# One MoE layer's down weights move from SyncE's load queue to ScalarE's

## The chip, the cores and the metric

The kernel runs on one core of a Trainium2 chip. The metric is device time in microseconds (us), as the median of several executions. The profile is of one execution. TensorE does the matmuls, VectorE and ScalarE the elementwise work, and SyncE (SP in the rows) issues nearly all DMA loads; ScalarE (ACT) can issue loads too, in a queue of its own.

## The reference

One decoder layer on 256 tokens of width 1024 in float32: a mixer of three kinds of attention, a layer norm, and then a mixture of experts, which is where the change lies. Of the experts this is what counts:

```python
logits = (xt @ router_w + router_b).astype(F32)
top_logit, top_e = lax.top_k(logits, TOP_K)          # 4 of 32 experts for each token
top_w = jax.nn.softmax(top_logit, axis=-1)
...
gu = xb @ w_gu[e] + b_gu[e]                           # 1024 -> 2048
gate = jnp.minimum(gu[:, :D_EXPERT], SWIGLU_LIMIT)
up = jnp.clip(gu[:, D_EXPERT:], -SWIGLU_LIMIT, SWIGLU_LIMIT)
act = gate * jax.nn.sigmoid(SWIGLU_ALPHA * gate) * (up + 1.0)
y = act @ w_dn[e] + b_dn[e]                           # 1024 -> 1024
```

Each expert's result is weighted and added to the rows of its tokens, and a second layer norm follows. The weights of one expert are 8 MB for gate-up and 4 MB for down, 384 MB for all 32.

## The kernel before

The mixer and the router take the first part of the span. From then on TensorE goes through the 32 experts in order, one after another: `gate_up` (8 slices of 128 rows against the expert's tokens, up to 64 of them), the activation on VectorE and ScalarE, transposes, and `down`. Work that belongs to other experts is placed between: gathering the next pair's tokens, and `combine`, which adds finished outputs into four banks that stay open to the end. An even and an odd expert make a pair; the loop runs over pairs.

The weights lie in three slots in the on-chip memory: two for gate-up (even and odd experts) and one for down. Each slot is loaded in four chunks, of 2 MB for gate-up and 1 MB for down, and each chunk has its own semaphore, so `gate_up` and `down` wait chunk by chunk. A chunk of a slot may be loaded again when TensorE has used it: `guc` counts the gate-up chunks used and `dn_used` the down chunks.

An expert with more than 64 tokens has overflow blocks of 32 tokens (`extra_blocks`). Such a block runs between the gate-up and the down of its expert and uses both slots once more; `xguc` and `xdnc` count the chunks that it has used. In this data there are two such blocks. In `extra_act_transposes`, TensorE runs three filler products (`stay_busy`, two matmul instructions each in the rows) while it waits for the activation.

All weight loads are issued by SyncE in one queue, in an order written out by hand. In the loop over pairs, `next_gu` issues the gate-up of expert e+2 as the chunks of gate-up of e are used, and `next_dn` then issues the down of expert e+1 as the chunks of down of e are used. In the last three pairs (`IN_ORDER`) `next_dn` comes ahead of `next_gu`:

```python
with sp.Fori(0, PAIRS - 1 - IN_ORDER) as i:
    for par in range(2):
        count_extra_blocks(2 * i + par)
        next_gu(i, par)
        next_dn(i, par)
with sp.Fori(PAIRS - 1 - IN_ORDER, PAIRS - 1) as i:
    for par in range(2):
        count_extra_blocks(2 * i + par)
        next_dn(i, par)
        next_gu(i, par)
```

ScalarE, for each expert, computes the sigmoid part (`sigmoid`), copies the transposed activations for `down` (`act_columns`), takes its part in overflow blocks, and then copies half of the result out of bank PB[7] (`expert_output`), for which it waits until all four down chunks are used. After the loop, SyncE loads the second layer norm's parameters and stores the output.

Of the kernel before, what the change touches and what calls it, by code (L numbers as in the profile page):

```python
# [13 lines left out]
P = 128  # L14
# [3 lines left out]
KT = D // P  # L18
# [2 lines left out]
N_EXPERTS = 32  # L21
TOP_K = 4
PAIRS = N_EXPERTS // 2
IN_ORDER = 3
SLOTS = 64

XSLOTS = 32
# [3 lines left out]
DN_CHUNKS = 4  # L31
# [26 lines left out]
def hybrid_layer(nc, x, w_in, b_in, pos_k, pos_v, w1_k, w2_k, w1_v, w2_v, g_out, w_out, ln1_g, ln1_b,  # L58
                 router_w, router_b, w_gu, b_gu, w_dn, b_dn, ln2_g, ln2_b, out):
    with ExitStack() as ctx:  # L60
# [3 lines left out]
        def sem(name):  # L64
            return ctx.enter_context(nc.semaphore(name))
# [6 lines left out]
        dn_slot = reg_dn.rearrange("p (k n) -> p k n", k=KT)  # L72
# [154 lines left out]
        sp = [take(768) for _ in range(2)]  # L227
# [23 lines left out]
        PB = [ctx.enter_context(nc.psum_tensor(f"PB{i}", [P, 512], F32)) for i in range(8)]  # L251
# [8 lines left out]
        s = {n: sem("s_" + n) for n in names}  # L260
        s_win = [sem(f"s_win{i}") for i in range(len(W_IN_GROUPS))]
        s_gul = [[sem(f"s_gul{e}{c}") for c in range(GU_CHUNKS)] for e in range(2)]
        s_dnl = [[sem(f"s_dnl{e}{c}") for c in range(DN_CHUNKS)] for e in range(2)]
# [59 lines left out]
        def _(sp_):  # L323
            sp = sp_
# [25 lines left out]
            dn_v = w_dn[0].rearrange("e (h p m) n -> e p h m n", p=P, h=2)  # L350

            def load_gu(i, par, c):
                kk = KT // GU_CHUNKS
                src = gu_v[2 * i + par] if isinstance(i, int) else gu_v[bass.ds(2 * i + par, 1)].rearrange("e p h m n -> (e p) h m n")
                sp.dma_start(gu_slot[par][:, kk * c:kk * c + kk, :], src[:, c // 2, 2 * (c % 2):2 * (c % 2) + 2, :]).then_inc(s_gul[par][c], 16)

            def load_dn(i, par, c):
                kk = KT // DN_CHUNKS
                src = dn_v[2 * i + par] if isinstance(i, int) else dn_v[bass.ds(2 * i + par, 1)].rearrange("e p h m n -> (e p) h m n")
                sp.dma_start(dn_slot[:, kk * c:kk * c + kk, :], src[:, c // 2, 2 * (c % 2):2 * (c % 2) + 2, :]).then_inc(s_dnl[par][c], 16)  # L360

            def count_extra_blocks(e):

                n = sp.value_load(nx[0:1, e:e + 1] if isinstance(e, int) else nx[0:1, bass.ds(e, 1)], min_val=0, max_val=MAX_EXTRA)
                sp.reg_add(xcount, xcount, n)

            def use_by_extra_blocks(c):

                return sp.snap(sp.snap(xcount, min_val=0, max_val=96) * 4 + (c + 1), min_val=1, max_val=4 * 97)
# [32 lines left out]
                load_gu(0, 1, c)  # L402
            sp.wait_ge(s["op"], 12)
            for c in range(DN_CHUNKS):
                load_dn(0, 0, c)
            sp.wait_ge(s["nx_ok"], 1)

            def next_gu(i, par):

                for c in range(GU_CHUNKS):  # L410
                    xc = use_by_extra_blocks(c)
                    sp.wait_ge(s["guc"], i * (2 * GU_CHUNKS) + (par * GU_CHUNKS + c + 1))
                    sp.wait_ge(s["xguc"], xc)
                    load_gu(i + 1, par, c)

            def next_dn(i, par):
                for c in range(DN_CHUNKS):
                    xc = use_by_extra_blocks(c)
                    sp.wait_ge(s["dn_used"], i * (2 * DN_CHUNKS) + (par * DN_CHUNKS + c + 1))
                    sp.wait_ge(s["xdnc"], xc)  # L420
                    load_dn(i + par, 1 - par, c)

            with sp.Fori(0, PAIRS - 1 - IN_ORDER) as i:
                for par in range(2):

                    count_extra_blocks(2 * i + par)
                    next_gu(i, par)
                    next_dn(i, par)


            with sp.Fori(PAIRS - 1 - IN_ORDER, PAIRS - 1) as i:
                for par in range(2):
                    count_extra_blocks(2 * i + par)
                    next_dn(i, par)
                    next_gu(i, par)
            count_extra_blocks(N_EXPERTS - 2)
            next_dn(PAIRS - 1, 0)


            sp.wait_ge(s["guc"], (N_EXPERTS - 1) * GU_CHUNKS)  # L440
# [98 lines left out]
        def _(act):  # L539
# [145 lines left out]
            def extra_slots():  # L685

                act.reg_add(xcount, xcount, 1)
                xc = act.snap(xcount, min_val=1, max_val=96)
                act.wait_ge(s["xga"], xc)
                act.activation(xrows, PB[4][:, 0:256], ACT.Copy).then_inc(s["xgs"], 1)  # L690
                act.wait_ge(s["xgt"], xc)
                act.activation(yx[:, 0:KT * XSLOTS], PB[4][:, 256:512], ACT.Copy).then_inc(s["xxg"], 1)

            def extra_sigmoid():
                act.wait_ge(s["xgok"], act.snap(xcount, min_val=1, max_val=96))
                act.activation(act_x[0:64, :], gt[0:64, :], ACT.Gelu_apprx_sigmoid).then_inc(s["xsig"], 1)

            def extra_act_copy():
                xc = act.snap(xcount, min_val=1, max_val=96)
                act.wait_ge(s["xct"], xc)  # L700
                act.activation(CTx[:, :, :].rearrange("p b t -> p (b t)"), PB[7][:, 0:256], ACT.Copy)\
                   .then_inc(s["xctd"], 1)
                act.wait_ge(s["xat"], xc)
                act.activation(actTx[:, :, :].rearrange("p c s -> p (c s)"), PB[6][:, 0:256], ACT.Copy)\
                   .then_inc(s["xactT"], 1)

            def extra_outputs():
                act.wait_ge(s["xdnc"], act.snap(act.snap(xcount, min_val=0, max_val=96) * 4 + DN_CHUNKS, min_val=1, max_val=4 * 97))
                act.activation(yx, PB[6][:, :], ACT.Copy).then_inc(s["xyd"], 1)  # L709
# [5 lines left out]
            def act_columns(bank, n):  # L715
                act.wait_ge(s["at"], n)
                act.activation(actT[:, :, :].rearrange("p c s -> p (c s)"), PB[bank][:, :], ACT.Copy)\  # L717
                   .then_inc(s["actT"], 1)

            def combine_weights(n):  # L720

                act.wait_ge(s["ct"], n)
                act.wait_ge(s["comb"], n)
                act.activation(CT[:, :, :].rearrange("p b t -> p (b t)"), PB[6][:, 0:256], ACT.Copy)\
                   .then_inc(s["ct_sb"], 1)

            def expert_output(e, n):
                act.wait_ge(s["dn_used"], n * DN_CHUNKS)
                act.activation(ysb[64 * e:64 * e + 64, 1, :], PB[7][64:128, :], ACT.Copy).then_inc(s["ysb_ok"], 1)  # L729

            def extra_blocks(t):
                n = act.value_load(nx[0:1, t:t + 1] if isinstance(t, int) else nx[0:1, bass.ds(t, 1)], min_val=0,
                                   max_val=MAX_EXTRA)
                with act.If(n > 0):
                    with act.Fori(0, n):
                        extra_slots()
                        extra_sigmoid()
                        extra_act_copy()
                        extra_outputs()
                act.nop()  # L740
# [7 lines left out]
            extra_blocks(0)  # L748
            act_columns(5, 1)
            combine_weights(1)  # L750
            expert_output(0, 1)
            with act.Fori(0, PAIRS - 1) as i:
                sigmoid(2 * i + 2)
                slots_to_sbuf(0, 6, 2 * i + 3)
                act_columns(5, 2 * i + 2)
                slots_to_sbuf(1, 4, 2 * i + 4)
                extra_blocks(2 * i + 1)
                expert_output(1, 2 * i + 2)
                sigmoid(2 * i + 3)
                act_columns(5, 2 * i + 3)  # L760
                combine_weights(i + 2)
                extra_blocks(2 * i + 2)
                expert_output(0, 2 * i + 3)

            for b in range(TB):
                for h in range(2):
                    c = slice(512 * h, 512 * h + 512)
# [14 lines left out]
        def _(pe):  # L782
# [6 lines left out]
            def mm(o, l, r, start, stop):  # L789
                return mm_(o, l, r, start=start, stop=stop, skip_group_check=True)  # L790
# [13 lines left out]
            def stay_busy(bank, n):  # L804

                for _ in range(n):
                    mm(bank[:, 0:2 * P], ident, before, True, True)
# [35 lines left out]
            for j in range(16):  # L843
                for kv in range(2):
                    t = kvp[kv][j // 8]
                    c = 36 * (j % 8) + 2 * (j // 8)
# [363 lines left out]
                pe.wait_ge(s["xxg"], xc)  # L1210

            def extra_act_transposes():
                stay_busy(PB[7], 3)
                xc = pe.snap(xcount, min_val=1, max_val=96)
                pe.wait_ge(s["xact"], pe.snap(xc + 1, min_val=2, max_val=97))

                for b in range(TB):
                    ins = tr(PB[7][:, P * b:P * b + P], ohwx[:, b, :], ident)
                ins.then_inc(s["xct"], 1)
                for c in range(4):  # L1220
                    ins = tr(PB[6][:, 64 * c:64 * c + 64], every_fourth(act_x[0:64, :], c), ident[0:64, 0:64])
                ins.then_inc(s["xat"], 1)
# [642 lines left out]
```

## Time and profile before

| | us |
|---|---|
| median of 3 runs (1138.37 to 1143.19) | 1138.51 |
| the profiled execution, whole time | 1143.82 |
| its span, first to last instruction | 1141.7 |
| TensorE matmuls busy | 1073.3 (94%) |
| VectorE busy | 239.8 (21%) |
| ScalarE busy | 151.4 (13%) |
| loads of SyncE's queue (q1), share of 16 DMA engines | 90.2% |
| loads of ScalarE's queue (q10), share of 16 DMA engines | 0.2% |

The profiled execution is one of those near the upper end of the runs. Busy time is not the time that an engine sets: it has to be read stretch by stretch, together with what ended each wait.

### The profile page before, as it was taken

Reading aid. Unit: us, or ns where it says so; the run is one execution under the profiler, and the core shown is the slowest. Engines: PE = TensorE matmul, PEld = TensorE weight load, DVE = VectorE, ACT = ScalarE, POOL = GpSimd, SP = SyncE. Lnnn points to the kernel's source line nnn. Section 1 sums busy time; section 2 is a strip of 40 time slices with the busy share of each in tenths; the row PEclk is TensorE's granted clock in tenths of the full one; section 3 lists DMA queues with packets and bytes.
Section 4 is the critical chain, followed back from the end, with each engine's and each line's share of the span. In section 5 each row is a group of like instructions: output and inputs, shape, how many; then the busy total and the mean of one; then the engine's idle time right before and its main releaser. Section 6 shows DMA issues by size and latency. Waiting matters only on the chain.

```text
span 1141.7 us, 14858 instructions
## 1 busy us (share of the span) xinstructions
PE 1073.3 (94%) x5456; PEld 469.5 (41%) x5457; DVE 239.8 (21%) x736; ACT 151.4 (13%) x316; POOL 21.4 (2%) x50
## 2 busy tenths in 40 slices
PE   7999999988999999999999999999999999999994
PEld 6777654332434343333333333434333334433331
DVE  2354653211111111110111101111111111211113
ACT  2044511110011010100010100101010101111010
POOL 2000210000000000000000000000000000000000
PEclk9999999999899999999999999999999999999997
DMA  9633459969999999999999999999999999999991
GB/s 312 238 136 75 183 203 398 383 285 401 377 428 424 427 427 425 428 424 427 427 425 427 420 374 429 427 427 426 426 427 428 425 424 427 424 429 424 427 423 71
DMA packets 49268, 426.33 MB, mean 373 GB/s; under 512 B 5065, under 2 KB 8954, under 8 KB 16442
## 3 DMA queue, kind: packets, MB, share of 16 engines
q1 hardware_dynamic: 48666, 425.37, 90.2%
q10 hardware_dynamic: 576, 0.61, 0.2%
q8 instruction: 17, 0.28, 0.1%
q14 instruction: 9, 0.07, 0.0%
HBM read 424.91 MB, written 1.05 MB: 373 GB/s over the span
## 4 chain that ended last, share of the span: by engine, by line
PE 65%; DMA 30%; DVE 2%; issue 1%; ACT 1%; SPq 0%; DVEq 0%
PE PB L790 63%; DMA WB<-in_w_down_dram 26%; DMA WB<-in_w_gate_up_dram 3%; PE PB L1165 1%; DMA X<-in_x_dram 0%; PE PB L797 0%; DVE S L1573 0%; PE PB L894 0%; DVE S L1831 0%; DVE S L1607 0%; DVE K L1822 0%; DVE X L1612 0%; PE PB L895 0%; PE PB L896 0%; DVE K L1590 0%
## 5 line engine op out<-in xcount | busy, mean ns | idle before, releaser
L790 PE MATMUL PB<-WB,S 128*64 128x512 f32 (+5 forms) x3456 | 761.2, 595 | 42.8 <-DMA WB<-in_w_down_dram 27.1
L790 PEld LDWEIGHTS PB<-WB,S 128*64 128x64 f32 (+2 forms) x3456 | 259.1, 140 | 523.2 <-issue 453.8
L1708 DVE TENSOR_SCALAR S<-PB 128x512 f32<-128x512 f32 (+1 forms) x34 | 23.5, 691 | 482.8 <-PE PB L790 482.8
L790 PE MATMUL PB<-S 32*64 32x512 f32 (+5 forms) x464 | 107.9, 582 | 1.5 <-ACT S L709 1.4
L713 ACT ACTIVATE S<-S 128x512 f32<-128x512 f32 x32 | 20.2, 630 | 457.4 <-DVE S L1708 457.4
L1750 DVE COPY S<-PB 64x512 f32<-64x512 f32 x31 | 21.2, 683 | 282.0 <-PE PB L790 282.0
L790 PEld LDWEIGHTS PB<-S,X 128*128 128x128 f32 x512 | 59.7, 192 | 12.6 <-issue 12.2
L790 PE MATMUL PB<-S,X 128*128 128x128 f32 x512 | 63.9, 279 | 0.1
L790 PE MATMUL PB<-S,WB 128*128 128x256 f32 (+2 forms) x336 | 62.2, 385 | 0.4 <-ACT S L550 0.4
L790 PEld LDWEIGHTS PB<-S 32*64 32x64 f32 (+5 forms) x464 | 32.9, 146 | 63.6 <-issue 59.4
L790 PEld LDWEIGHTS PB<-S,WB 128*128 128x128 f32 (+1 forms) x336 | 48.2, 175 | 11.9 <-issue 2.0
L729 ACT ACTIVATE S<-PB 64x512 f32<-64x512 f32 x31 | 18.4, 593 | 250.8 <-PE PB L790 250.8
L790 PE MATMUL PB<-WB 128*64 128x128 f32 (+10 forms) x324 | 41.0, 337 | 0.9 <-DVE WB L1817 0.9
L790 PEld LDWEIGHTS PB<-WB 128*64 128x64 f32 (+3 forms) x324 | 27.4, 154 | 14.5 <-issue 9.7
L717 ACT ACTIVATE S<-PB 128x512 f32<-128x512 f32 x32 | 19.1, 597 | 44.7 <-PE PB L1165 44.7
L1712 DVE SCALAR_TENSOR_TENSOR S<-S 128x512 f32<-128x512 f32 (+1 forms) x34 | 23.5, 692 | 6.7 <-ACT S L713 6.6
L1709 DVE TENSOR_SCALAR S<-PB 128x512 f32<-128x512 f32 (+1 forms) x34 | 23.2, 681 | 0.1
L1165 PEld LDWEIGHTS PB<-K,S 128*128 128x128 f32 x128 | 19.2, 205 | 8.0 <-DVE S L1712 4.9
L677 ACT ACTIVATE S<-PB 128x512 f32<-128x512 f32 x32 | 19.1, 597 | 18.0 <-PE PB L790 18.0
L528 POOL TENSOR_TENSOR K<-K 128x1 f32<-128x1 f32 x4 | 3.1, 763 | 970.4 <-DVE K L1825 958.6
L590 ACT ACTIVATE WB<-WB 128x128 f32<-128x128 f32 (+1 forms) x40 | 17.7, 443 | 20.8 <-DVE WB L1465 20.8
L1165 PE MATMUL PB<-K,S 128*128 128x128 f32 x128 | 20.4, 282 | 0.0
(219 smaller groups left out, 339.0 us busy)
## 6 DMA issues: line engine op xcount, KB each, us to landing
WB<-in_w_gate_up_dram SPq DMA_DIRECT2D x128, 2048.0 KB, 24.7
WB<-in_w_down_dram SPq DMA_DIRECT2D x128, 1024.0 KB, 21.0
WB<-in_w_in_dram SPq DMA_DIRECT2D x3, 2048.0 KB, 15.6
WB<-in_w_in_dram SPq DMA_DIRECT2D x1, 2144.0 KB, 10.6
WB<-in_w_in_dram SPq DMA_DIRECT2D x2, 1024.0 KB, 10.9
WB<-in_w_out_dram SPq DMA_DIRECT2D x2, 1024.0 KB, 10.8
WB<-in_w_out_dram SPq DMA_DIRECT2D x1, 2048.0 KB, 7.9
WB<-in_w_in_dram SPq DMA_DIRECT2D x1, 1040.0 KB, 13.0
```

What stands on the lines that cost most here:

```text
L528: pool.tensor_tensor(st[:, o + 2:o + 3], st[:, o + 1:o + 2], half[:, 0:1], ALU.pow).then_inc(s["lnp"], 1)
L590: ins = act.activation(l[:, a:b], l[:, a:b], ACT.Exp, bias=nmx[u % 3][:, c:c + 1], accum_out=sm[u % 3][:, c:c + 1])
L677: act.activation(xg[:, 4 * h:4 * h + 4, :].rearrange("p k s -> p (k s)"), PB[bank][:, :], ACT.Copy)\
L713: act.activation(act_sb, gt, ACT.Gelu_apprx_sigmoid).then_inc(s["sig"], 1)
L717: act.activation(actT[:, :, :].rearrange("p c s -> p (c s)"), PB[bank][:, :], ACT.Copy)\
L729: act.activation(ysb[64 * e:64 * e + 64, 1, :], PB[7][64:128, :], ACT.Copy).then_inc(s["ysb_ok"], 1)
L790: return mm_(o, l, r, start=start, stop=stop, skip_group_check=True)
L1165: ins = tr(PB[5][:, P * c:P * c + P], every_fourth(act_sb, c), ident)
L1708: ts(g, gate, LIMIT, None, ALU.min).then_inc(s[g_ok], 1)
L1709: ts(u, up, LIMIT, -LIMIT, ALU.min, ALU.max).then_inc(s[clip], 1)
L1712: stt(a, u, 1.0, a, ALU.add, ALU.mult).then_inc(s[done], 1)
L1750: cp(ysb[64 * e:64 * e + 64, 0, :], PB[7][0:64, :]).then_inc(s["ysb_dv"], 1)
```

## The change

SyncE keeps the loads of gate-up, and of the first expert's down (`load_first_dn`). All other down loads are issued by ScalarE, in a new function `next_dn` that stands ahead of each `expert_output`: it waits for `dn_used` chunk by chunk and issues the chunk of the next expert. With the down loads gone from SyncE, the second loop with the other order and `IN_ORDER` go too, and so do the waits on `xdnc` ahead of down loads. The three fillers in `extra_act_transposes` are taken out.

```diff
-            def load_dn(i, par, c):
+            def load_first_dn(c):
                 kk = KT // DN_CHUNKS
-                src = dn_v[2 * i + par] if isinstance(i, int) else ...
-                sp.dma_start(dn_slot[:, kk * c:kk * c + kk, :], src[:, c // 2, ...]).then_inc(s_dnl[par][c], 16)
+                sp.dma_start(dn_slot[:, kk * c:kk * c + kk, :], dn_v[0][:, c // 2, ...]).then_inc(s_dnl[0][c], 16)
...
-            def next_dn(i, par):
-                for c in range(DN_CHUNKS):
-                    xc = use_by_extra_blocks(c)
-                    sp.wait_ge(s["dn_used"], i * (2 * DN_CHUNKS) + (par * DN_CHUNKS + c + 1))
-                    sp.wait_ge(s["xdnc"], xc)
-                    load_dn(i + par, 1 - par, c)
-
-            with sp.Fori(0, PAIRS - 1 - IN_ORDER) as i:
+            with sp.Fori(0, PAIRS - 1) as i:
                 for par in range(2):
                     count_extra_blocks(2 * i + par)
                     next_gu(i, par)
-                    next_dn(i, par)
-            with sp.Fori(PAIRS - 1 - IN_ORDER, PAIRS - 1) as i:
-                for par in range(2):
-                    count_extra_blocks(2 * i + par)
-                    next_dn(i, par)
-                    next_gu(i, par)
             count_extra_blocks(N_EXPERTS - 2)
-            next_dn(PAIRS - 1, 0)
...
+            def next_dn(t, par):
+                kk = KT // DN_CHUNKS
+                src = dn_v[t] if isinstance(t, int) else dn_v[bass.ds(t, 1)].rearrange("e p h m n -> (e p) h m n")
+                for c in range(DN_CHUNKS):
+                    act.wait_ge(s["dn_used"], (t - 1) * DN_CHUNKS + (c + 1))
+                    act.dma_start(dn_slot[:, kk * c:kk * c + kk, :], src[:, c // 2, ...]).then_inc(s_dnl[par][c], 16)
...
             combine_weights(1)
+            next_dn(1, 1)
             expert_output(0, 1)
             with act.Fori(0, PAIRS - 1) as i:
...
                 extra_blocks(2 * i + 1)
+                next_dn(2 * i + 2, 0)
                 expert_output(1, 2 * i + 2)
...
                 extra_blocks(2 * i + 2)
+                next_dn(2 * i + 3, 1)
                 expert_output(0, 2 * i + 3)
...
             def extra_act_transposes():
-                stay_busy(PB[7], 3)
```

## Rows read from the trace of the kernel before

**Rows 1.** The page: span, TensorE in tenths and DMA rate of 40 slices, DMA packets.

```profile
span 1141.7 us, 14858 instructions
...
PE   7999999988999999999999999999999999999994
...
GB/s 312 238 136 75 183 203 398 383 285 401 377 428 424 427 427 425 428 424 427 427 425 427 420 374 429 427 427 426 426 427 428 425 424 427 424 429 424 427 423 71
DMA packets 49268, 426.33 MB, mean 373 GB/s; under 512 B 5065, under 2 KB 8954, under 8 KB 16442
```

**Rows 2.** Stretches: from:to, length, each engine's busy us, granted clock, DMA share, GB/s.

```profile
169.00:171.00 2.00, 1.60 (x16) 1.34 (x9) 1.90 (x6) 0.28 (x1) 0.70 (x1) 1.00 1.16 434
...
169.00:175.00 6.00, 4.77 (x38) 3.31 (x30) 5.67 (x14) 1.47 (x3) 1.94 (x2) 1.00 1.05 359
...
230.00:240.00 10.00, 8.21 (x83) 3.27 (x86) 0.00 (x0) 1.96 (x4) 0.00 (x0) 1.00 0.26 85
240.00:300.00 60.00, 53.80 (x251) 19.97 (x243) 7.67 (x20) 4.79 (x9) 0.00 (x0) 0.91 0.97 392
300.00:425.00 125.00, 125.00 (x632) 50.90 (x630) 18.11 (x49) 12.86 (x22) 0.00 (x0) 1.00 1.01 427
425.00:628.00 203.00, 185.83 (x888) 68.22 (x884) 28.65 (x82) 17.85 (x31) 0.00 (x0) 1.00 1.01 426
...
640.00:700.00 60.00, 56.12 (x325) 21.70 (x322) 7.34 (x14) 6.52 (x13) 0.00 (x0) 0.94 0.97 400
...
286.00:288.00 2.00, 2.00 (x6) 0.68 (x4) 0.00 (x0) 0.00 (x0) 0.00 (x0) 0.50 0.98 418
...
1064.00:1070.00 6.00, 4.40 (x20) 1.26 (x20) 0.00 (x0) 0.00 (x0) 0.00 (x0) 1.00 1.02 434
```

**Rows 3.** TensorE in order of time, mid-loop: start us, us, instructions, idle before and releaser.

```profile
451.78 15.67 PE L790 MATMUL PB<-WB,S 128*64 128x512 f32 x72 [0.55 <-DMA WB<-in_w_down_dram]
...
473.94 1.94 PE L790 MATMUL PB<-WB,S 128*64 128x512 f32 x8 [1.23 <-DMA WB<-in_w_down_dram]
...
628.89 15.67 PE L790 MATMUL PB<-WB,S 128*64 128x512 f32 x72 [0.55 <-DMA WB<-in_w_down_dram]
```

**Rows 4.** The chain that ended last, in order of time: start us, us, what.

```profile
365.64 25.43 PE PB L790 x118
...
417.74 7.93 PE PB L790 x40
```

**Rows 5.** TensorE in order of time, the last two experts.

```profile
1069.66 3.65 PE L790 MATMUL PB<-WB,S 128*64 128x512 f32 x16 [1.24 <-DMA WB<-in_w_gate_up_dram]
1074.56 3.65 PE L790 MATMUL PB<-WB,S 128*64 128x512 f32 x16 [1.24 <-DMA WB<-in_w_gate_up_dram]
...
1083.48 10.52 PE L790 MATMUL PB<-WB,S 128*64 128x512 f32 x48
...
1118.29 10.01 PE L790 MATMUL PB<-WB,S 128*64 128x512 f32 x32 [4.23 <-issue]
```

**Rows 6.** SyncE's queue in order of time: start us, us to the last issue, loads.

```profile
656.96 5.47 SPq L355 DMA_DIRECT2D WB<-in_w_gate_up_dram  x4
...
1056.09 5.49 SPq L360 DMA_DIRECT2D WB<-in_w_down_dram  x4
```

**Rows 7.** The line that issues down loads (L360): time from issue to landing.

```profile
DMA to landing us min/median/max: 5.2/21.0/29.8
```

**Rows 8.** One of ScalarE's loads (L658): time of the issue in ns, and landing.

```profile
L658 ACTq DMA_DIRECT2D S<-in_b_gate_up_dram x1: 356/356/356, 166.7 to 166.7; - x1
...
DMA to landing us min/median/max: 7.2/7.2/7.2
```

**Rows 9.** TensorE in order of time, first overflow block: the fillers and the transposes.

```profile
242.27 1.56 PE L790 MATMUL PB<-K 128*128 128x256 f32 x6
...
244.70 0.44 PE L1218 MATMUL PB<-K,S 128*128 128x128 f32 x2 [0.86 <-DVE S L1712]
```

**Rows 10.** TensorE in order of time, after the first expert of the loop.

```profile
285.50 15.07 PE L790 MATMUL PB<-WB,S 128*64 128x512 f32 x55 [4.10 <-issue]
```

More of the change, by code:

```diff
@@ L23 @@
 PAIRS = N_EXPERTS // 2
-IN_ORDER = 3
 SLOTS = 64
@@ L355, in load_gu @@
                 sp.dma_start(gu_slot[par][:, kk * c:kk * c + kk, :], src[:, c // 2, 2 * (c % 2):2 * (c % 2) + 2, :]).then_inc(s_gul[par][c], 16)
-            def load_dn(i, par, c):
+            def load_first_dn(c):
                 kk = KT // DN_CHUNKS
-                src = dn_v[2 * i + par] if isinstance(i, int) else dn_v[bass.ds(2 * i + par, 1)].rearrange("e p h m n -> (e p) h m n")
-                sp.dma_start(dn_slot[:, kk * c:kk * c + kk, :], src[:, c // 2, 2 * (c % 2):2 * (c % 2) + 2, :]).then_inc(s_dnl[par][c], 16)
+                sp.dma_start(dn_slot[:, kk * c:kk * c + kk, :], dn_v[0][:, c // 2, 2 * (c % 2):2 * (c % 2) + 2, :]).then_inc(s_dnl[0][c], 16)
             def count_extra_blocks(e):
@@ L404, in _ @@
             for c in range(DN_CHUNKS):
-                load_dn(0, 0, c)
+                load_first_dn(c)
             sp.wait_ge(s["nx_ok"], 1)
@@ L725, in combine_weights @@
                    .then_inc(s["ct_sb"], 1)
+            dn_v = w_dn[0].rearrange("e (h p m) n -> e p h m n", p=P, h=2)
+            def next_dn(t, par):
[3 more added lines that the diff above has]
+                    act.wait_ge(s["dn_used"], (t - 1) * DN_CHUNKS + (c + 1))
+                    act.dma_start(dn_slot[:, kk * c:kk * c + kk, :], src[:, c // 2, 2 * (c % 2):2 * (c % 2) + 2, :]).then_inc(s_dnl[par][c], 16)
             def expert_output(e, n):
```

## The prediction

> **What bounds the kernel now.** I read the page first. TensorE is busy nearly everywhere and the DMA engines carry about 425 GB/s in most slices after the first quarter, so two things are close to full at once, and the averages do not say which one sets the end [rows 1]. The view by stretches separates them [rows 2]. From 300 us on, the DMA rate is 426 to 427 GB/s both where TensorE is never idle (300 to 425) and where it is (425 to 628). A stretch with a full DMA and a full TensorE is TensorE using up loads that were made ahead; it ends when nothing is ahead any more. From 300 us the loads therefore set the pace, and the only later stretch with slack is 640 to 700 (400 GB/s). Before 300 us it is the other way round: at 230 to 240 the rate is 85 GB/s: TensorE worked on an overflow block, and no slot was free to load into.
>
> Two prices per expert follow. Loads: the last down chunk of one expert lands where TensorE stops waiting, 451.78, and six experts later at 628.89, so one expert's 12 MB take 177.11 / 6 = 29.52 us [rows 3]. Gate-up is two thirds of it (19.68 us, 4.92 a chunk; the waits of the tail show 4.90 [rows 5]) and down one third (9.84, 2.46 a chunk). TensorE: in the stretch without waits two experts take 417.74 - 365.64 = 52.10, so one takes 26.05 [rows 4]. Each expert thus leaves 3.47 us of waiting.
>
> The timeline of TensorE then shows which load the wait falls on. In the middle it is down's, in waits of up to 1.23 us a chunk [rows 3], because down of expert e stands in the queue behind gate-up of e+1. At the end, where the last three pairs are issued down first, it is gate-up of expert 30: its chunk 3 lands at 1074.56 [rows 5]. From there TensorE never waits for a load again, and its own path sets the end. At 1074.56 the loads still to land are down of 30 (issued 1056.09 [rows 6], behind gate-up of 30), gate-up of 31 and down of 31: 39.36 us of transfers, all hidden. That is as much as can be left at this point.
>
> **The change, part by part.** The bytes are the same, and whenever TensorE waits for a load, some load is outstanding. So while the loads set the pace, another order can gain only where the DMA idles (640 to 700), and can win or lose at the end.
>
> *Order at the end.* Now down of 30 is issued in its own queue during down of 29 and moves beside gate-up of 30. Whatever part x of it goes first delays chunk 3 of gate-up by x, and TensorE's path after that chunk is unchanged. I work x out for the steady cycle, with time 0 at chunk 3 of gate-up of e. Down of e starts 1083.48 - 1074.56 = 8.92 later [rows 5]. A down chunk is 8 matmuls of 15.67 / 72 = 0.218 us, 1.74 [rows 3], so the first slot chunk is free at 10.66. The shortest time from issue to landing of a down chunk is 5.2 us [rows 7], 2.7 more than its transfer, so down of e+1 begins to flow at 13.36. Let r be what is left of down of e at time 0. If the engines take one packet from each queue in turn, a gate-up row is one packet of 16 KB and a down row one of 8 KB: the page's 49268 - 16442 = 32826 packets of 8 KB or more are 256 loads of 128 rows, 32768, and a few others [rows 1]. Down then gets a third while both flow. Gate-up of e+1 has 19.68 - (13.36 - r) = 6.32 + r left at 13.36, and half of that goes over in down beside it; so the next r is 9.84 - (6.32 + r) / 2, which settles at r = 4.45, **x = 5.4 us**. Down's remainder lands at 3r = 13.4; TensorE needs its chunk 3 at 8.92 + 5.22 = 14.1, so this just holds. With equal shares in bytes the same working gives r = 1.76, x = 8.1; down first of all gives 9.8; if down gets less than a third it is late, which is a rival below. That the queues alternate at all is seen: a 256 KB load of ScalarE's queue landed in 7.2 us beside a full SP queue [rows 8], but not in what share. I take a third.
>
> The Trainium skill (DMA: Bandwidth & Descriptors, Queues, rings and completion order) says that each DMA engine goes round the queues that have work, a packet from each. By that rule x would be 5.4 too, and equal shares would be unlikely.
>
> *Idle DMA recovered.* 640 to 700 lost 60 x (427 - 400) / 427 = 3.8 us [rows 2]: the queue ran dry during the second overflow block. In the new cycle 19.68 + 4.45 = 24.1 us of loads are outstanding when chunk 3 of gate-up lands. From that chunk (628.89 + 1.74 + 3 x 3.48 = 641.1) to the first reload allowed by the block (656.96 [rows 6]) are 15.9 us, so the queue does not run dry: **-3.8**. If the order stays as it was, 0.
>
> *Fillers.* Six matmuls of 1.56 us each overflow block go. They end at 243.83 and the transposes behind them start at 244.70, held by VectorE [rows 9]; so nothing is gained, and TensorE's pause before the transposes grows from 0.86 to 2.4 us. The clock already falls around there (mean 0.91 in 240 to 300, with a second fall at 286 in it [rows 2]). That second fall, to 0.50 after a pause of 4.10 us, cost 15.07 - 55 x 0.218 = 3.1 us [rows 10], the bound above; 0 the one below. I take **+1.0**, for the first block alone, where TensorE sets the pace of the loads; at the second the loads set it.
>
> *Clock at the end.* Now the 3.47 us of waiting fall together. Gate-up chunks land every 7.4 us at two thirds of the rate, chunk 3 at 29.5; TensorE begins gate-up at 8.92 + 6.96 = 15.9 and would want chunk 3 at 26.3: one wait of 3.2 us. Waits of 1.24 us left the clock at 1.00, pauses of 4.10 and 4.23 brought it to 0.50, the 1.2 GHz level, for some 6 us; the second cost 10.01 - 32 x 0.218 = 3.0 us [rows 2, 5, 10]. 3.2 lies between. In mid-kernel such a fall is hidden, since it uses up waiting; after expert 30's chunk 3 it is on the path. 0 to 3.0, taken at half: **+1.5**.
>
> *Costs at nothing.* ScalarE's issues take 0.36 us [rows 8]; three of four lie under the down matmuls, and the fourth delays its copy of PB[7], which TensorE needs a gate-up later (14 us). The waits that go before them (`dn_used`) are those that `expert_output` behind them has anyway. On SP nothing waits any more behind a down load; as the DMA was full, an earlier issue buys only the 3.8 counted. Dropping the waits on `xdnc` is free, since ScalarE has passed the overflow block.
>
> **Sum:** 5.4 - 3.8 + 1.0 + 1.5 = +4.1 us. The profiled execution's own time is 1143.82 (span 1141.7 and 2.1 around it), 5.3 above the median of 1138.51; I know no place for these 5.3 and move both alike: 1147.9 profiled, **1142.6 as the median**. Its own range, from the bounds: +1.6 to +7.6, 1140.1 to 1146.1.
>
> **Rivals.** *Down comes late.* If down gets less than a third of the engines while gate-up loads are outstanding, gate-up of 31 is in before down of 30. Chunk 3 of down of 30 then lands at 1074.56 + 9.84 + 19.68 = 1104.1, where TensorE began it at 1083.48 + 5.22 = 1088.7: +15.4, nothing recovered, fillers +1.0: 1154.9. For it: the margin above is 0.7 us. Against it: the 7.2 us landing.
>
> *Mixing two queues costs rate.* Where ScalarE's small loads ran beside SP's, 169 to 175 us, the rate was 359 GB/s [rows 2]. Those loads have 32 rows of at most 8 KB, these 128 rows, so I doubt that it carries over; the whole fall, 16%, over the 775 us from 300 to 1075 would be over 140 us. One per cent is 7.8 us: 1150.4.
>
> *Two queues raise the rate* (the side of faster). The same 775 us at a higher rate: it decides from 4.1 + 5.7 = 9.8 us, 1.3%, 432.5 GB/s: 1132.8. For it: 434 GB/s stood in 169 to 171, as both queues moved. Against it: the share in use is 1.00 or more already with one queue [rows 2].
>
> The Trainium skill (the same page, Rules for kernel authors) says that spreading loads over issuing engines does not help bandwidth and saves only issue time. By that rule this rival drops out and the sum stays +4.1. By the page's fabric ceiling of 435 GB/s (Specifications) an estimate of the most is 1.9%.
>
> *Down gets half or more:* x of 8.1 to 9.8 makes the sum 6.8 to 8.5: 1146.
>
> *The end doesn't feel it:* if the fillers or an altered code fetch leave TensorE behind the loads until the end, x is nothing, and the time stays within 2 us of 1138.5.
>
> **How the numbers follow.** A third for down 0.50; late 0.12; half or more 0.12; rate lost 0.08; rate gained 0.12; end not felt 0.06. 0.5% (5.7 us) is what a measurement of this kernel can tell from no change. Slower: a fifth of the first, all of late, half or more and rate lost, 0.42 less a little for small losses, 0.40. Faster: most of rate gained, 0.10. Same: 0.50. The range leaves out the late case and the larger losses above and the larger gains below: 1136 to 1152.
>
> **What would show it.** Order: in the trace after, waits on gate-up's chunk 3, one of about 3 us an expert, and hardly any on down; chunk 3 of gate-up of 30 lands some 5 us nearer the end of all loads. Late: waits on down instead, 15 us lost at the end. Idle: 640 to 700 at 427 GB/s. Rate: 300 to 1075 at anything but 426 to 427 makes the prediction wrong by 7.8 us for each per cent. Clock: values of 0.50 after the long waits. Fillers: a longer fall in 240 to 255.

## The result and the profile after

The changed kernel takes 1169.37 us (median of 4 runs, 1168.16 to 1174.26) against 1138.44 for the kernel before (4 runs, 1136.06 to 1143.19): a ratio of 1.0273, with an interval of 1.0247 to 1.0299. It is 31 us slower, and outside the predicted range of 1136 to 1152. The profiled execution took 1169.63 us with a span of 1167.5, 25.8 over the span in [rows 1], and the account below is of these. They are some 5 us fewer than the difference of the medians, as the profiled execution of before lay 5.3 us above its median.

From the page after, the span, the granted clock and the DMA rate in 40 slices, and the two load queues with packets, MB and share of the 16 engines:

```profile
span 1167.5 us, 14708 instructions
...
PEclk9999999999989999999999999999999999989998
...
GB/s 311 248 111 73 185 236 411 308 340 425 426 427 426 426 428 425 428 427 425 427 426 425 247 418 426 427 428 426 426 427 425 426 427 427 425 427 425 418 180 37
...
q1 hardware_dynamic: 30810, 295.34, 61.2%
q10 hardware_dynamic: 18432, 130.64, 27.0%
```

The loads are still at 425 to 428 GB/s from the tenth slice to the 37th, with one exception: around the second overflow block one slice fell to 247 (374 before) and the next to 418. The stretches show the same more finely (from:to, length, each engine's busy us, granted clock, DMA share, GB/s):

```profile
240.00:300.00 60.00, 55.83 (x274) 20.85 (x268) 7.67 (x20) 4.79 (x9) 0.00 (x0) 0.97 0.99 414
300.00:425.00 125.00, 115.44 (x565) 45.74 (x562) 18.11 (x49) 11.99 (x21) 0.00 (x0) 0.96 1.01 426
425.00:628.00 203.00, 188.42 (x896) 70.84 (x896) 26.72 (x72) 18.11 (x32) 0.00 (x0) 0.97 1.01 426
640.00:700.00 60.00, 54.62 (x328) 20.25 (x326) 7.55 (x22) 6.13 (x12) 0.00 (x0) 0.97 0.82 336
656.00:660.00 4.00, 3.19 (x35) 2.37 (x34) 0.41 (x3) 1.69 (x3) 0.00 (x0) 1.00 0.00 0
...
1074.00:1114.00 40.00, 35.74 (x177) 14.56 (x174) 5.28 (x11) 3.77 (x7) 0.00 (x0) 0.96 0.93 390
1114.00:1128.00 14.00, 14.00 (x59) 4.46 (x59) 3.52 (x15) 5.41 (x7) 0.00 (x0) 1.00 0.75 280
```

Against [rows 2]: the rate where the loads set the pace is what it was, 426. What is new is that TensorE already waits in 300 to 425 (115.44 us busy, where it had been 125.00), that 640 to 700 lost rate (336 for 400, with nothing at all moving from 656 to 660), and that the DMA is no longer full from 1074 to 1114 (390 GB/s, where it had been 424).

TensorE in order of time tells which load it waits for (start, us, instructions, idle time before and what ended it):

```profile
343.60 18.34 PE L786 MATMUL PB<-WB,S 128*64 128x512 f32 x72 [5.26 <-DMA WB<-in_w_down_dram]
...
461.21 17.37 PE L786 MATMUL PB<-WB,S 128*64 128x512 f32 x72 [4.29 <-DMA WB<-in_w_down_dram]
489.35 15.67 PE L786 MATMUL PB<-WB,S 128*64 128x512 f32 x72 [0.21 <-DMA WB<-in_w_down_dram]
519.32 17.37 PE L786 MATMUL PB<-WB,S 128*64 128x512 f32 x72 [3.66 <-DMA WB<-in_w_down_dram]
...
1092.21 17.37 PE L786 MATMUL PB<-WB,S 128*64 128x512 f32 x72 [4.26 <-DMA WB<-in_w_down_dram]
...
1147.88 6.23 PE L786 MATMUL PB<-WB,S 128*64 128x512 f32 x28 [0.68 <-issue]
```

All nineteen waits on down are like these five: ahead of 72 matmuls that begin with the last 8 of a down, its chunk 3. The first is at 338, where before TensorE had no wait up to 425 [rows 2, 4]; the last is down of 29, near the end. The view of waits puts all of it on down, and none on gate-up:

```profile
PE PB L786 <- DMA WB<-in_w_down_dram: 56.9, 19, 5.3
```

The chain that ended last shows how long such a chunk takes. Its 1 MB needs 2.46 us of the engines by itself, and landed 29.42 us after its issue:

```profile
314.14 29.42 DMA WB<-in_w_down_dram
```

A down is four such chunks in one queue, and its 4.19 MB at a third of 426 GB/s take 29.5 us. That a third is what it gets, the queues of two short stretches show (q1 is SyncE's queue with gate-up, q10 ScalarE's with down; packets, MB, share). While both have work, from 452 to 461:

```profile
q1 hardware_dynamic: 175, 2.61, 68.2%
q10 hardware_dynamic: 177, 1.25, 33.0%
```

and once gate-up has no free slot left to load into, from 469 to 472:

```profile
q10 hardware_dynamic: 159, 1.19, 94.8%
q1 hardware_dynamic: 22, 0.10, 8.0%
```

The two queues move the same number of packets, and a gate-up packet is twice as large: down gets 1.25 of 3.86 MB. Down is served at full rate only when gate-up has run out of slots. So gate-up is always loaded as far ahead as its two slots allow, and down, which TensorE needs sooner, comes last.

**Where 25.8 us went.** TensorE began chunk 3 of down of 29 at 1092.21. In the kernel before, down of 29 began here (TensorE in order of time):

```profile
1053.89 10.52 PE L790 MATMUL PB<-WB,S 128*64 128x512 f32 x48
```

Its chunk 3 follows after 24 matmuls of 0.218 us, at 1059.1; after is 33.1 us later. The DMA had idled more: 640 to 700 lost 60 x (427 - 336) / 427 = 12.8 us, for 3.8 before, and 240 to 300 lost 3.1 us less (414 for 392). That is 5.9 of the 33.1. The rest is order, and it can be weighed: what was still to be loaded and stored from that moment to the end. Before, from 1059.1 on (all queues):

```profile
DMA packets 3016, 24.95 MB, mean 302 GB/s; under 512 B 341, under 2 KB 341, under 8 KB 1109
```

and after, from 1092.21 on:

```profile
DMA packets 2212, 13.26 MB, mean 176 GB/s; under 512 B 256, under 2 KB 256, under 8 KB 1024
...
q10 hardware_dynamic: 1140, 8.29, 27.8%
q1 hardware_dynamic: 1070, 4.95, 16.1%
```

11.69 MB more had gone ahead of that chunk, 27.4 us at 426 GB/s; 27.4 + 5.9 = 33.3. Of the 4.95 MB in q1, 1.05 are the layer norm's parameters and 1.05 the output: only 2.85 of gate-up were left. All of gate-up of 30, and 5.5 of the 8.4 MB of gate-up of 31, had been loaded before the last chunk of down of 29. In exchange TensorE's own path from there on is 75.3 us instead of 82.6: 7.3 shorter, and 6.6 of that is the pause of 4.23 us with the 3.0 of slow clock behind it [rows 5], of which a pause of 0.68 is left. 33.1 - 7.3 = 25.8.

### The profile page after: what moved, and what is told of

Same layout as the page of the kernel before. It is cut to its first block, busy times and chain, and to the rows that moved or that the text cites. A ratio compares the mean times of both kernels' runs of the same rounds, so it can differ in the third digit from the quotient of the medians.

```text
span 1167.5 us, 14708 instructions
## 1 busy us (share of the span) xinstructions
PE 1077.2 (92%) x5444; PEld 468.9 (40%) x5445; DVE 239.8 (21%) x736; ACT 151.4 (13%) x316; POOL 21.5 (2%) x50
## 3 DMA queue, kind: packets, MB, share of 16 engines
HBM read 424.91 MB, written 1.05 MB: 365 GB/s over the span
## 4 chain that ended last, share of the span: by engine, by line
PE 51%; DMA 45%; DVE 2%; issue 1%; ACT 1%; ACTq 0%; DVEq 0%
PE PB L786 49%; DMA WB<-in_w_down_dram 44%; PE PB L1161 1%; DMA X<-in_x_dram 0%; PE PB L793 0%; DVE S L1568 0%; PE PB L890 0%; DVE S L1826 0%; DVE S L1602 0%; DVE K L1817 0%; DVE X L1607 0%; PE PB L891 0%; PE PB L892 0%; DVE K L1585 0%; ACT S L660 0%
## 6 DMA issues: line engine op xcount, KB each, us to landing
WB<-in_w_gate_up_dram SPq DMA_DIRECT2D x128, 2048.0 KB, 17.6
```

## The experiments

Two theories stood at the start. *Order*: the rate of the loads is the same, but alternation by packets lets gate-up run ahead and down fall behind; the time is lost where the DMA runs dry and at the end, and another share or order gives it back. *Cost of two queues*: loads from two queues, or ScalarE's issues between its own work, cost time as such; then any kernel with down in ScalarE's queue stays slow. The fillers were a third suspect, to be separated. The ratios are to the kernel before, measured together with each experiment; its median lay between 1138.3 and 1141.2, so a difference of two kernels that were not measured together is uncertain by some 3 us.

**Fillers alone: the kernel before without them.**

```diff
             def extra_act_transposes():
-                stay_busy(PB[7], 3)
```

> The kernel before, with only the three fillers taken out. Order theory (the loss is the place of the down loads among the gate-up loads): not slower than 1140 us; if the code-fetch pauses of 4.10 and 4.23 us go with the fillers' code, as the trace after suggests, 1128 to 1133. Filler theory (the loss is the clock of TensorE without fillers): 1150 or more.

Measured: 1134.94 us, ratio 0.9966 (0.9945 to 0.9987). The fillers' part of the change gains 4.5 us; 1128 to 1133 had been expected if the pauses went altogether. In TensorE's order of time the two pauses have shrunk, 4.10 to 0.81 and 4.23 to 1.72 [rows 10, 5]:

```profile
285.69 14.81 PE L790 MATMUL PB<-WB,S 128*64 128x512 f32 x68 [0.81 <-issue]
...
1113.12 6.23 PE L790 MATMUL PB<-WB,S 128*64 128x512 f32 x28 [1.72 <-issue]
```

With the first pause gone, 280 to 300 ran at 423 GB/s instead of 353: loads that are made earlier there count to the end.

**The queue alone: the changed kernel with its fillers.** The line above is put back.

> The changed kernel with the three fillers put back, so the move of the down loads alone. Order theory: 1165 to 1180 us, at the upper end if the two code-fetch pauses come back with the fillers. Filler theory: back to 1138 to 1145.

Measured: 1174.97 us, ratio 1.0303 (1.0258 to 1.0349). The move of the queue costs 1174.97 - 1139.47 = 35.5 us; without the fillers 1169.37 - 1134.94 = 34.4. The pauses are back (four, 7.3 us in sum, for 2.3 in the changed kernel).

**Equal packets, by halving gate-up's rows.** The changed kernel, each gate-up chunk as two loads with rows of 8 KB (the waits count 32 instead of 16):

```diff
-                sp.dma_start(gu_slot[par][:, kk * c:kk * c + kk, :], src[:, c // 2, 2 * (c % 2):2 * (c % 2) + 2, :]).then_inc(s_gul[par][c], 16)
+                for j in range(kk):
+                    sp.dma_start(gu_slot[par][:, kk * c + j:kk * c + j + 1, :], src[:, c // 2, 2 * (c % 2) + j:2 * (c % 2) + j + 1, :]).then_inc(s_gul[par][c], 16)
```

> The changed kernel, but each 2 MB gate-up chunk is loaded by two 1 MB loads, so that its packets are 8 KB like those of down, and the queues share by equal halves if they take turns packet by packet. Order theory: TensorE's waits go from down to gate-up, the DMA does not run dry in the second overflow block, and the time falls to 1132 to 1147 us. If two queues or ScalarE's issuing are the cost in themselves: within 4 us of 1169.

Measured: 1151.79 us, ratio 1.01 (1.0066 to 1.0134): 17.6 us of the loss are gone, though the time stays above the expected 1132 to 1147. The waits have moved to gate-up, all of them, and the dry stretch 640 to 700 is full. From the view of waits:

```profile
PE PB L787 <- DMA WB<-in_w_gate_up_dram: 44.5, 11, 6.3
```

and by stretches:

```profile
640.00:700.00 60.00, 54.48 (x318) 20.32 (x316) 9.29 (x24) 7.38 (x14) 0.00 (x0) 0.94 1.01 422
```

While both queues have work, from 445 to 450, the packets are as equal as before, and now so are the shares:

```profile
q10 hardware_dynamic: 145, 1.06, 50.8%
q1 hardware_dynamic: 144, 1.05, 50.4%
```

Two queues, ScalarE's issues unchanged, and half instead of a third of the engines to down: for these 17.6 us, order is what acted. The rate is 422 and not 426, which a later run with the same rows in one queue prices.

**One queue, gate-up first to the end: the kernel before without its second loop.** What the order alone costs, with no second queue: `IN_ORDER = 0`.

> The kernel before with one queue, but gate-up first in the last three pairs too (no change of order at the end). Order theory: 1150 to 1158 us, 15.4 more than before from the end alone, since down of 30 then stands behind gate-up of 31, with the waits on down to the end. If the order at the end counts for nothing and two queues are the cost: 1136 to 1141.

Measured: 1152.57 us, ratio 1.0117 (1.0085 to 1.0149), 13.1 us slower. TensorE waits on down to the end, in many short waits, and 640 to 700 kept 421 GB/s:

```profile
PE PB L785 <- DMA WB<-in_w_down_dram: 44.1, 67, 1.2
```

So down behind one gate-up costs 13.1 us. The change cost 35.5 with the same fillers: its down stands further back than behind one gate-up, and the dry stretch comes on top.

**One queue, down first throughout, without fillers.** The kernel before with `IN_ORDER = PAIRS - 1`.

> The kernel before, one queue, without fillers, and with down first in all pairs and not only in the last three. Order theory: the end is that of the kernel before, and only the 2 to 4 us of dry DMA around the second overflow block are to be had: 1129 to 1136 us. If down first costs in the early stretch where TensorE sets the pace, since gate-up is issued later there: 1138 or more.

Measured: 1160.12 us, ratio 1.019 (1.0169 to 1.0211). That is on the side of the expectation's second branch. This order starves the DMA early, where it should be making loads ahead; 240 to 300 has 305 GB/s for the 415 of the same kernel with the mixed order (next to nothing moves from 240 to 255), and 640 to 700 has 356 for 410:

```profile
240.00:300.00 60.00, 56.16 (x268) 20.97 (x260) 7.67 (x20) 4.79 (x9) 0.00 (x0) 0.97 0.74 305
```

A queue in order waits at its head for a down slot, though gate-up slots are free: the mixed order issues gate-up into them from 236 on, this one only at 260. The order that is best at the end is not best from the start.

**Holding gate-up back in the changed kernel.** Four kernels made gate-up wait for down's landings, to put down first again while both queues stay. In the first, the last three pairs issue gate-up of e+2 when all of down of e+1 has landed; in the second, all pairs do.

```diff
+            def down_landed(i, par):
+                for c in range(DN_CHUNKS):
+                    sp.wait_ge(s_dnl[1 - par][c], 16 * (i + 1 + par))
...
                     count_extra_blocks(2 * i + par)
+                    down_landed(i, par)
                     next_gu(i, par)
```

> The changed kernel; in the last three pairs SyncE waits, ahead of the gate-up loads of expert e+2, until the down of e+1 has landed. Order theory: TensorE's waits go from down to gate-up over the last six experts, which is worth up to 6 x 3.47 = 20.8 us; the dry DMA of the second overflow block stays. 1146 to 1156 us. If the loss lay in two queues as such: within 4 us of 1169.

> The changed kernel; throughout the loop SyncE waits, ahead of the gate-up loads of expert e+2, until the down of e+1 has landed. Order theory: waits on gate-up instead of down, the DMA full in the second overflow block as well (640 to 700 at 420 GB/s or more), the end as before: 1132 to 1144 us. If the loss lay in two queues as such, or in ScalarE's late issues: 1165 or more.

Measured: 1175.12 us, ratio 1.0315 (1.0297 to 1.0333), and 1254.1 us, ratio 1.1001 (1.0982 to 1.1021). Both expectations missed, and the second lies in the branch that stood for a cost of two queues as such. The waits did go to gate-up where gate-up was held, but the hold itself empties the queues: in the first 107 GB/s from 930 to 940,

```profile
930.00:940.00 10.00, 10.00 (x46) 3.76 (x44) 4.24 (x15) 1.61 (x3) 0.00 (x0) 1.00 0.26 107
```

and in the second 371 to 397 GB/s in six stretches between 300 and 1114, with 113.5 us of waits:

```profile
PE PB L791 <- DMA WB<-in_w_gate_up_dram: 113.5, 43, 3.7
```

So the landing of a whole down is too late a signal to issue on. With the engines dry, these two do not decide between the theories.

The next two hold chunk by chunk: gate-up chunk c of e+2 waits for down chunk c of e+1 alone, in the last three pairs, and from the seventh pair on.

```diff
                 for c in range(GU_CHUNKS):
+                    if hold:
+                        sp.wait_ge(s_dnl[1 - par][c], 16 * (i + 1 + par))
                     xc = use_by_extra_blocks(c)
```

> The changed kernel; in the last three pairs each gate-up chunk c of expert e+2 waits, before SyncE issues it, until chunk c of the down of e+1 has landed (a finer hold than that for the whole down). Order theory: little dry DMA, waits go from down to gate-up, 1147 to 1158 us, with the dry second overflow block left as it is. If any hold leaves the DMA as dry as the hold on the whole down did, or the queues as such are the cost: 1165 or more.

> The same hold chunk by chunk, but from the seventh pair (expert 12) on, so ahead of the second overflow block. Order theory: both parts come back, the end and the dry stretch in 640 to 700: 1134 to 1148 us. If the dry stretch has another cause than gate-up running ahead: as the hold at the end alone, 1147 to 1158, or more.

Measured: 1160.62 us, ratio 1.0173 (1.0151 to 1.0196), just above its expectation; and 1161.54 us, ratio 1.0178 (1.0158 to 1.0199), well above, in the branch for another cause of the dry stretch. The waits did not go to gate-up either: 45.2 and 43.6 us of them are still on down, 4.0 and 6.5 on gate-up. In the first the DMA falls dry once, at the changeover (927 to 1045):

```profile
927.00:1045.00 118.00, 114.57 (x556) 44.19 (x552) 18.32 (x51) 11.64 (x20) 0.00 (x0) 0.99 0.95 397
```

118 x 30 / 427 = 8.3 us are lost there, and the kernel is still 8.8 us faster than the changed one: by this sum, an estimate, the order at the end alone was worth about 17. In the second the DMA falls dry at the changeover, 560 to 580, and again at 660 to 680. Both times gate-up is held for a down that ScalarE begins to issue late, at 570.53 and, behind the overflow block, at 671.99:

```profile
560.00:580.00 20.00, 20.00 (x92) 7.12 (x90) 4.93 (x16) 2.20 (x4) 0.00 (x0) 1.00 0.60 224
660.00:680.00 20.00, 18.45 (x94) 6.54 (x96) 0.95 (x2) 1.96 (x4) 0.00 (x0) 0.91 0.41 150
```

So this run does not show what caused the dry stretch of the changed kernel. The runs with rows of one size do: there nothing is held, and it is full (422 and 429 GB/s).

**The price of 8 KB rows: one queue, no fillers, gate-up in 8 KB rows.** The loads of the third experiment, in the kernel of the first.

> The kernel before without fillers, one queue, with each gate-up chunk loaded in two loads of 8 KB rows. If the smaller rows alone cost the 1% of rate seen in the changed kernel with 8 KB rows (422 for 427 GB/s over 775 us): 1140 to 1146 us, some 8 more than without fillers. If that 1% came from two queues with equal packets: 1133 to 1138.

Measured: 1143.71 us, ratio 1.0027 (1.001 to 1.0044), with 422 GB/s from 425 to 628. The smaller rows cost 1143.71 - 1134.94 = 8.8 us. That leaves 1151.79 - 1143.71 = 8.1 us net of rate for two queues with equal packets, in order or as such; it holds a gain of 2.8 us at 640 to 700 (422 for 402).

**Equal packets, by doubling down's rows.** The changed kernel with down as two loads of 2 MB, rows of 16 KB; a half slot is loaded again when both its chunks are used. TensorE's waits and the first down's load follow the halves (not shown).

```diff
-                for c in range(DN_CHUNKS):
-                    act.wait_ge(s["dn_used"], (t - 1) * DN_CHUNKS + (c + 1))
-                    act.dma_start(dn_slot[:, kk * c:kk * c + kk, :], src[:, c // 2, 2 * (c % 2):2 * (c % 2) + 2, :]).then_inc(s_dnl[par][c], 16)
+                for h in range(2):
+                    act.wait_ge(s["dn_used"], (t - 1) * DN_CHUNKS + (2 * h + 2))
+                    act.dma_start(dn_slot[:, 4 * h:4 * h + 4, :], src[:, h, :, :]).then_inc(s_dnl[par][h], 16)
```

> The changed kernel, but the down of an expert is loaded in two loads of 2 MB with 16 KB rows in place of four of 1 MB with 8 KB rows, so that its packets are as large as those of gate-up; a half of the slot is loaded again when two chunks of it are used. Order theory with shares by packet: waits go from down to gate-up as with 8 KB gate-up rows, at the full 426 to 427 GB/s and with no dry stretch at the second overflow block, so 8 us above the kernel before without fillers (1134.9): 1139 to 1148. If the 8 KB gate-up rows helped for another reason, or the coarser reload makes down late again: 1158 or more.

Measured: 1135.32 us, ratio 0.9969 (0.9948 to 0.9989): better than expected. All 34 us are back, and the kernel stands beside the first experiment's, 0.3% faster than before, both with intervals under 1. While both queues have work, 485 to 490, they again move about as many packets each, and now almost as many bytes:

```profile
q1 hardware_dynamic: 80, 1.15, 53.9%
q10 hardware_dynamic: 74, 0.98, 46.3%
```

The waits are on gate-up alone:

```profile
PE PB L785 <- DMA WB<-in_w_gate_up_dram: 33.0, 10, 5.9
```

and by stretches nothing falls dry at the second overflow block, at 428 to 429 GB/s:

```profile
425.00:628.00 203.00, 190.87 (x910) 71.48 (x906) 31.18 (x95) 17.85 (x31) 0.00 (x0) 0.97 1.01 428
640.00:700.00 60.00, 54.71 (x302) 18.36 (x304) 7.67 (x20) 6.10 (x12) 0.00 (x0) 0.94 1.01 429
```

It is level with the first experiment although its loads ran ahead: from 300 to 1074 they moved 331.61 MB, those of the first experiment 328.91. The 2.70 MB between are 6.3 us at 428 GB/s: 2.7 from a fuller 640 to 700 (429 for 410), and some 3.6 from the larger rows. Net of rate, then, about 4 of the third experiment's 8.1 us are here too, by this estimate, hidden by the faster stream. What is settled is that the 34 us are not the price of two queues as such: same queues, same engine that issues. Whether the 4 us are order or a small price of two queues is open; one queue with these rows was not run.

## Why the prediction was wrong

**What held.** The bound: the rate did not change (426), and TensorE uses loads as they come. The packet shares, a third of the bytes to down: 175 and 177 packets, 1.25 of 3.86 MB. The Trainium skill (DMA: Bandwidth & Descriptors, Queues, rings and completion order) has each DMA engine go round its queues packet by packet; this trace agrees, in the numbers of those two rows. The costs put at nothing did not make the loss: with all of them, ScalarE's issues included, the third experiment stays 8.1 us above its counterpart with one queue, and the runs do not split these 8.1 between order and such costs. "Mixing two queues costs rate" and "two queues raise the rate" are out, by 426 in three stretches and by 422 with 8 KB rows in one queue and in two; the Trainium skill (same page, Rules for kernel authors) says that spreading loads over issuing engines does not help bandwidth, and this agrees.

**The step that failed** is *Order at the end*: "the next r is 9.84 - (6.32 + r) / 2, which settles at r = 4.45, x = 5.4 us", with the line that down's remainder "just holds", 13.4 against 14.1. That working put time 0 at a wait on gate-up, and so assumed the state that it then found. Its margin was 0.7 us, and it was never asked which state TensorE comes in with. The trace gives it: TensorE arrived at 300 with gate-up loaded ahead, and the first wait was on down, at 338, with no wait in the 64 gate-up matmuls behind it. From there nothing turned it round. A third of the bytes is just down's share of an expert, so beside a flowing gate-up, down never gains on it; it catches up only in the moments when gate-up has no slot, and when TensorE goes on and frees the next, the same begins again. At the nineteenth wait, 1092, it was still down. That another state on entry would have lasted as well is argued from the two cycles, not run. With equal packets, whether gate-up's rows are halved or down's doubled, the cycle is of the kind that the prediction described: waits on gate-up, few and long.

The rival "down comes late", at 0.12, names this state, but its +15.4 was also too small. It counted gate-up of 31 ahead of down of 30. One queue with gate-up first does that much, and measured 13.1. With two queues the order loss in loads was 27.4 us: gate-up of 30 and two thirds of that of 31 went ahead of down of 29.

**Idle DMA recovered**, -3.8, had the wrong sign: 640 to 700 lost 12.8 us instead of 3.8, +9.0. The working rested on the failed step, 24.1 us of loads outstanding at the overflow block. With gate-up a full two slots ahead there is nothing to load while the block holds all slots, hence 0 GB/s from 656 to 660. Where the waits fall on gate-up the recovery is as predicted: 422 and 429.

**Fillers**, +1.0, measured -4.5 (and -5.6 between the changed kernel and the one with its fillers put back). I costed the six matmuls in their own place and the clock behind them. What they did lay elsewhere, 40 us behind the first block and near the end: TensorE's pauses of 4.10 and 4.23 us, for which its row names no releaser but "issue", shrink when the fillers go. The trace shows more of the first. It ends at the same time with fillers and without, 285.50 and 285.69, and in both a packet of the instruction queue is moved between 283 and 284; but with them TensorE has done 2 matmuls ahead of the pause, and without them 20 (kernel before, first experiment):

```profile
280.33 1.07 PE L790 MATMUL PB<-WB,S 128*64 128x512 f32 x2
...
280.37 4.51 PE L790 MATMUL PB<-WB,S 128*64 128x512 f32 x20
```

That fits a wait for the next instructions, at a place that the removed lines shift. It is argued from these rows; no run tests it.

**Clock at the end**, +1.5, was taken between 0 and 3.0. The rows agree: 72 matmuls take 17.37 us after a wait of 4.29 (the granted clock is 0.50, the 1.2 GHz level, from 463 to 465) and 15.67 after one of 0.21, 1.7 us for a long wait. Behind waits of 3.2 us both are seen, 17.13 (at 578) and 15.67 (at 637): the forecast's 3.2 did lie between. In mid-kernel the 1.7 uses up waiting; at 1092.21 it is paid once.

By steps, then, in the span: order +27.4 for 5.4; dry DMA +9.0 for -3.8; the early stretch -3.1 and the path behind the last wait -7.3, both mostly with the pauses that shrank when the fillers went, for +2.5 of fillers and clock together. The terms make 26.0, the spans 25.8.

## What to carry to other kernels

Two load queues that share the DMA engines are served by packets, so the one with the smaller rows gets fewer bytes: give queues that must keep pace rows of one size (here that was worth 17.6 us with the smaller rows and 34 with the larger, which also ran faster), or keep the order in one queue by hand. A cycle worked out from a steady state has to be checked against the state that the kernel enters it with, above all when its margin is under a microsecond. At the end of a load-bound loop, weigh the bytes still to come at the last wait: what has been loaded ahead of the awaited chunk is what the order costs.

## What the runs showed of the hardware beyond this

Taking filler matmuls out of a block that runs twice gained 4.5 us, and with them went most of two pauses far from them (4.10 to 0.81 us at 285, 4.23 to 1.72 near the end). And the row size shows in the rate at 8 and 16 KB: 422 GB/s with all weights in 8 KB rows, 426 with gate-up in 16 KB and down in 8 KB, 428 to 429 with all in 16 KB; the step from 426 to 422 cost 8.8 us (7.0 by the two ratios).
